# A hybrid decoder step on one core: second and last norm summed per token, output turned under a down projection in split products, first up weights loaded early

### What does this kernel compute?

```python
x = x + merge(h, oa, ob, w_gate, w_out_a, w_out_b, w_out)     # ends in (...) @ w_out, 1024 x 1024
u = rmsnorm(x, norm_ffn) @ w_up                               # 1024 -> 5632
c = causal 3-tap convolution of u per channel, plus bias
x = x + (silu(c_gate) * c_val) @ w_down                       # 2816 -> 1024
y = rmsnorm(x, norm_final)                                    # x * rsqrt(mean(x*x) + 1e-6) * gain
```

### Which lines change?

It does four things.

1. **Second norm in token order.** The squares of tile m-1 are multiplied on TensorE by one column of ones, right behind out tile m, three small float32 matmuls per tile (128, 32 and 128 tokens), giving three columns of sums with tokens on partitions. The root and the reciprocal work on 128x3. Three scaled identities times ones spread the result over the partitions of a PSUM bank, from which VectorE normalises. The low parts of x move from GpSimd to VectorE, and the first three up tiles are computed together, input tile by input tile.
2. **Early up weights.** The first group goes to a buffer of its own (`up0`) as soon as the gated mix is complete; groups 2 and 1 are loaded on SyncE's queue.
3. **Down projection in 16 pieces of split products** (11 input tiles by one output tile, 33 matmuls). ScalarE rounds weights and `ffT` to high parts, VectorE subtracts the weights' low parts, GpSimd those of `ffT` in 11 operations of 128x576.
4. **Output turned under it.** As each output tile is done, VectorE multiplies it by the gain, TensorE transposes it (three transposes) and adds its token sums (three small matmuls) after the next piece or so, and ScalarE copies it out. At the end only one factor per token is left to multiply in. Stores go out on SyncE's and ScalarE's queues.

The diff, cut to its core (`...` marks what is left out):

```diff
@@ sync
+            for c, tiles in ((2, 4), (1, 8)):
+                sp.wait_ge(mix_taken, 16 + tiles)
+                for hlf in range(2):
+                    sp.dma_start(slot_up(c % 2, hlf), w_up_v[:, :, hlf, 256 * c:256 * c + 256]).then_inc(w_in[c % 2], 16)
...
+            for n, dst in ((0, out["y_prompt"][0][0:P]), (2, out["y_sample"].rearrange("b t n -> (b t) n"))):
+                sp.wait_ge(y_out[n], 2)
+                sp.dma_start(dst, ynat[0:TOKENS[n][1], n, :]).then_inc(y_stored, 16)
@@ gpsimd
-            lower_stream(1)
-            for n, (t0, cnt) in enumerate(TOKENS):
...
+            for c in range(11):
+                pool.wait_ge(f_high, c + 1)
+                high = fhis[c // 4][:, 2 * (c % 4):2 * (c % 4) + 2, :]
+                nc.gpsimd.tensor_tensor(flo[:, 2 * c:2 * c + 2, :], ffT[:, 2 * c:2 * c + 2, :], high.bitcast(F32),
+                                        ALU.subtract).then_inc(f_split, 1)
@@ tensor
+            def token_sums(j):
+                pe.wait_ge(squared, j + 1)
+                for n in (0, 2, 1):
+                    t0, cnt = TOKENS[n]
+                    last = mm(ps[0:cnt, 7, n:n + 1], hT[:, j, t0:t0 + cnt], ones[:, 0:1], start=(j == n == 0),
+                              stop=(j == DT - 1 and n == 1))
+                return last
...
+                if m >= 1:
+                    token_sums(m - 1)
+            token_sums(DT - 1).then_inc(summed, 1)
+            pe.wait_ge(diag2_set, 3)
+            for n, (t0, cnt) in enumerate(TOKENS):
+                last = mm(ps[:, 7, t0:t0 + cnt], ones[0:cnt, :], diag2[0:cnt, n, 0:cnt], start=True, stop=True)
...
-            up(0)
+            for k in range(DT):
+                pe.wait_ge(x_split, DT + k + 1)
+                for q in range(3):
...
+            split_tile(3, whi, wlo, None).then_inc(tile_ready, 1)
...
+            def turn_y(m):
+                pe.wait_ge(y_made, m + 1)
+                if m >= 2:
+                    pe.wait_ge(y_copied, 2 * (m - 1))
+                for n, (t0, cnt) in enumerate(TOKENS):
+                    last = turn(ps[0:cnt, 4 + m % 2, n * P:n * P + P], yg[:, m, t0:t0 + cnt], ident)
                 last.then_inc(y_turned, 1)
+                pe.wait_ge(y_squared, m + 1)
+                for n in (0, 2, 1):
...
+            for p in range(16):
+                d, half, q = piece(p)
+                pe.wait_ge(f_split, 11 if half else 6)
+                pe.wait_ge(d_split, p + 1)
...
+                for k in range(11):
+                    f, opens, ends_it = 11 * half + k, half == k == 0, half == 1 and k == 10
+                    mm(bank, dhi[:, p % 3, k, :], fhi(f), start=opens, stop=False)
+                    mm(bank, dhi[:, p % 3, k, :], flo[:, f, :], start=False, stop=False)
+                    last = mm(bank, dlos[p % 3][:, k, :], fhi(f), start=False, stop=ends_it)
+                last.then_inc(tile_ready if half else half_used, 1)
+                if p >= 3 and p % 4 in (0, 3):
+                    m = p // 4 * 2 - (p % 4 == 0)
+                    turn_y(m)
+            turn_y(DT - 1).then_inc(y_summed, 1)
@@ scalar
-            act.wait_ge(tile_ready, T_OUT + 4)
-            load_up(0, 0)
+            act.wait_ge(mix_taken, 16)
+            for hlf in range(2):
+                act.dma_start(up0[:, hlf], w_up_v[:, :, hlf, 0:256]).then_inc(w_up0, 16)
...
+            def split_ff(c):
+                act.wait_ge(ff_done, 2 * c + 2)
+                copy(fhis[c // 4][:, 2 * (c % 4):2 * (c % 4) + 2, :], ffT[:, 2 * c:2 * c + 2, :]).then_inc(f_high, 1)
+            def upper_down(p):
+                d, half, q = piece(p)
+                if q == 0:
+                    act.wait_ge(w_in[1 - half], W_UP[1 - half] + 32 * 5 + 16 * (d + 1))
+                if p >= 3:
+                    wait_piece(act, p - 3)
+                copy(dhi[:, p % 3], piece_weights(p)).then_inc(d_high, 1)
@@ take_up
+                    if q == 2 and c >= 1:
+                        split_ff(c - 1)
...
+                    if c == 10 and q >= 2:
+                        upper_down(q - 2)
...
+            split_ff(10)
+            fn(small[:, 24:25], ones[:, 0:1], ACT.Sqrt)
...
+            for p in range(2, 16):
+                upper_down(p)
+                if p % 2 == 0:
+                    d, half, q = piece(p - 2)
+                    act.wait_ge(d_split, p)
+                    if d < 3:
+                        load(1 - half, slot11(1 - half), w_down_v[:, 11 * half:11 * half + 11, 256 * d + 256:256 * d + 512])
+                if p >= 5 and p % 4 in (1, 2):
+                    square_y(p // 4 * 2 - 2 + (p % 4 == 2))
+                if p >= 6 and p % 4 in (2, 3):
+                    copy_y(p // 4 * 2 - 2 + (p % 4 == 3))
+            square_y(6)
+            copy_y(6)
+            square_y(7)
+            act.wait_ge(y_meaned, 2)
+            fn(yrr, ysum, ACT.Sqrt).then_inc(y_rooted, 1)
+            act.wait_ge(y_root_set, 1)
+            fn(ynat[:, 1, 0:7 * P], ynat[:, 1, 0:7 * P], ACT.Copy, scale=yrr[:, 1:2]).then_inc(y_out[1], 1)
...
@@ vector
+            def norm_again(j):
+                v.scalar_tensor_tensor(out=hT[:, j, :], in0=xT[:, j, :], scalar=gcol[:, j, 1:2],
+                                       in1=ps[:, 7, 0:TOK], op0=ALU.mult, op1=ALU.mult).then_inc(normed, 1)
+            norm_again(0)
+            for j in range(DT):
+                if j + 1 < DT:
+                    norm_again(j + 1)
+                dve.wait_ge(x_high, DT + j + 1)
+                v.tensor_tensor(xlo[:, j, :], hT[:, j, :], xhi[:, j, :].bitcast(F32), ALU.subtract).then_inc(x_split, 1)
+            def lower_down(p):
+                dve.wait_ge(d_high, p + 1)
+                v.tensor_tensor(dlos[p % 3][:, :, :], piece_weights(p), dhi[:, p % 3].bitcast(F32), ALU.subtract
+                                ).then_inc(d_split, 1)
@@ convolve
+                    if c == 10 and q == 3:
+                        lower_down(0)
...
+            lower_down(1)
+            lower_down(2)
+            for p in range(16):
+                d, half, q = piece(p)
+                if half:
+                    m = 2 * d + q
+                    wait_piece(dve, p)
+                    v.tensor_tensor(xT[:, m, :], xT[:, m, :], ps[:, m % 4, 0:TOK], ALU.add).then_inc(down_taken, 1)
+                    dve.wait_ge(down_taken, m + 1)
+                    v.tensor_scalar(yg[:, m, :], xT[:, m, :], gcol[:, m, 2:3], None, ALU.mult).then_inc(y_made, 1)
+                if p + 3 < 16:
+                    lower_down(p + 3)
...
```

More of the change, by code:

```diff
@@ L346, in slot11, with fhi, piece, piece_weights @@
             return wbuf[:, s, 0:11 * 256].rearrange("p (k n) -> p k n", k=11)
+        sq = arena_k[:, 2304:2304 + DT * TOK].rearrange("p (m t) -> p m t", t=TOK)
+        yg = arena_k[:, 4784:4784 + DT * TOK].rearrange("p (m t) -> p m t", t=TOK)
+        ysum, yrr = small[:, 40:43], small[:, 44:47]
+        def fhi(k):
+            return fhis[k // 8][:, k % 8, :]
+        def piece(p):
+            return p // 4, p // 2 % 2, p % 2
+        def piece_weights(p):
+            d, half, q = piece(p)
+            return slot11(1 - half)[:, :, q * P:q * P + P]
+        def wait_piece(eng, p):
+            d, half, q = piece(p)
+            if half:
+                eng.wait_ge(tile_ready, T_DOWN + 2 * d + q + 1)
+            else:
+                eng.wait_ge(half_used, 2 * d + q + 1)
         block = ctx.enter_context(nc.Block())
@@ L515, in _ @@
             mm, turn = nc.tensor.matmul, nc.tensor.transpose
-            def sum_of_squares(use):
-                for j in range(DT):
-                    pe.wait_ge(squared, DT * (use - 1) + j + 1)
-                    last = mm(ps[:, 7, 0:TOK], ones[:, :], hT[:, j, :], start=(j == 0), stop=(j == DT - 1))
-                last.then_inc(summed, 1)
             def tile(bank, weights, moving, opens=True, stop=True, after=None, signal=normed):
@@ L803, in up @@
                     pe.wait_ge(w_split, c * 4 + q + 1)
-                    split_tile(q, whi, wlo, DT if first(c) and q == 0 else None).then_inc(tile_ready, 1)
+                    split_tile(q, whi, wlo, None).then_inc(tile_ready, 1)
             pe.wait_ge(mix_taken, 24)
-            up(0)
+            for k in range(DT):
+                pe.wait_ge(x_split, DT + k + 1)
+                for q in range(3):
+                    if k == 0:
+                        pe.wait_ge(w_split, q + 1)
+                    mm(ps[:, q, 0:TOK], whi[:, q, k, :], xhi[:, k, :], start=(k == 0), stop=False)
+                    mm(ps[:, q, 0:TOK], whi[:, q, k, :], xlo[:, k, :], start=False, stop=False)
+                    last = mm(ps[:, q, 0:TOK], wlo[:, q, k, :], xhi[:, k, :], start=False, stop=(k == DT - 1))
+                    if k == DT - 1:
+                        last.then_inc(tile_ready, 1)
@@ L1068, in _ @@
                 silu(c)
-            with act.Fori(0, 3) as d:
-                for half, s in ((0, 1), (1, 0)):
-                    if half == 0:
```

(26 more changed lines are left out.)

144 lines of the change are left out of this document (75 added, 69 removed).

### What does the profiler show before the change?

One profiled execution on the slowest core, in us unless ns is written; L12 is line 12 of the kernel. 1 busy time (PEld: TensorE's weight loads), 2 busy tenths in 40 slices (PEclk: granted clock), 3 DMA queues, 4 the chain that ended last, 5 costly groups with the idle time before them and its releaser, 6 DMA issues.

```text
span 698.1 us, 10227 instructions
## 1 busy us (share of the span) xinstructions
PE 608.2 (87%) x3752; PEld 487.3 (70%) x3752; DVE 357.0 (51%) x776; ACT 218.8 (31%) x496; POOL 53.1 (8%) x160
## 2 busy tenths in 40 slices
PE   5799998889869878989078999699999998999994
PEld 3799996655445544655036677599999997777773
DVE  4553564646567477685017413568787785000004
ACT  3364424412313123123310003366665764000111
POOL 1000006111211112111000000400000000000000
PEclk9999999998999899889579999799999999999997
DMA  8549758949989898991922233733563642434401
GB/s 264 214 145 341 282 183 308 362 163 382 310 293 375 312 342 287 339 375 56 400 67 55 83 129 109 240 120 121 171 190 120 193 130 83 107 107 141 165 0 68
DMA packets 102627, 141.97 MB, mean 203 GB/s; under 512 B 13101, under 2 KB 60345, under 8 KB 102588
## 3 DMA queue, kind: packets, MB, share of 16 engines
q1 hardware_dynamic: 49516, 74.50, 30.8%
q10 hardware_dynamic: 51968, 63.44, 27.1%
q0 software_dynamic: 1104, 3.54, 1.4%
HBM read 137.50 MB, written 6.32 MB: 206 GB/s over the span
## 4 chain that ended last, share of the span: by engine, by line
PE 70%; DVE 17%; DMA 5%; ACT 3%; issue 2%; SPq 2%; ACTq 0%; POOL 0%; DVEq 0%; POOLq 0%
PE ps L528 27%; PE ps L566 10%; PE ps L568 10%; PE ps L567 10%; DVE arena_k L1172 6%; PE ps L698 4%; SPq L395 2%; DMA wbuf<-in_w_in 2%; DMA arena_v<-in_cache_diff_v 1%; PE ps L733 1%; PE ps L742 1%; DMA wbuf<-in_w_up 1%; DVE arena_s L1398 1%; PE ps L838 1%; ACT arena_s L965 1%
## 5 line engine op out<-in xcount | busy, mean ns | idle before, releaser
L566 PE MATMUL ps<-xhi,whi 128*128 128x288 f32 x352 | 106.2, 302 | 5.7 <-POOL xlo L456 5.7
L567 PE MATMUL ps<-xlo,whi 128*128 128x288 f32 x352 | 104.7, 298 | 0.0
L568 PE MATMUL ps<-xhi,wlo 128*128 128x288 f32 x352 | 104.4, 297 | 0.0
L528 PE MATMUL ps<-arena_q,wbuf 128*128 128x288 f32 x352 | 87.3, 412 | 3.4 <-DVEq L1476 3.4
L528 PEld LDWEIGHTS ps<-arena_q,wbuf 128*128 128x128 f32 x352 | 67.9, 193 | 22.6 <-DVEq L1476 3.6
L528 PE MATMUL ps<-hT,wbuf 128*128 128x288 f32 x256 | 79.3, 473 | 0.5 <-ACT arena_q L942 0.5
L1172 DVE STREAM_TRANSPOSE arena_k<-arena_k 128x1024 f32<-128x1024 f32 x64 | 74.3, 1210 | 0.0
L566 PEld LDWEIGHTS ps<-xhi,whi 128*128 128x128 f32 x352 | 66.7, 189 | 7.2 <-issue 6.1
L528 PEld LDWEIGHTS ps<-hT,wbuf 128*128 128x128 f32 x256 | 56.4, 226 | 17.9 <-issue 0.7
L568 PEld LDWEIGHTS ps<-xhi,wlo 128*128 128x128 f32 x352 | 67.1, 191 | 0.0
L567 PEld LDWEIGHTS ps<-xlo,whi 128*128 128x128 f32 x352 | 67.1, 190 | 0.0
(11 more groups left out here) (207 smaller groups left out, 880.8 us busy)
## 6 DMA issues: line engine op xcount, KB each, us to landing
wbuf<-in_w_up ACTq DMA_DIRECT2D x22, 1024.0 KB, 7.7
arena_k<-in_cache_moba_k SPq DMA_DIRECT2D x64, 256.0 KB, 5.1
arena_k<-in_cache_diff_k SPq DMA_DIRECT2D x64, 256.0 KB, 5.8
arena_v<-in_cache_moba_v SPq DMA_DIRECT2D x64, 256.0 KB, 5.0
arena_v<-in_cache_diff_v SPq DMA_DIRECT2D x64, 256.0 KB, 6.6
wbuf<-in_w_down ACTq DMA_DIRECT2D x8, 1408.0 KB, 6.2
wbuf<-in_w_in ACTq DMA_DIRECT2D x5, 2048.0 KB, 16.3
wbuf<-in_w_gate ACTq DMA_DIRECT2D x8, 1024.0 KB, 8.3
```

What stands on the lines that cost most here:

```text
L528: last = mm(ps[:, bank, 0:TOK], w, x, start=(opens and k == 0), stop=(stop and k == len(moving) - 1))
L566: mm(ps[:, q, 0:TOK], high[:, q, k, :], xhi[:, k, :], start=(k == 0), stop=False)
L567: mm(ps[:, q, 0:TOK], high[:, q, k, :], xlo[:, k, :], start=False, stop=False)
L568: last = mm(ps[:, q, 0:TOK], low[:, q, k, :], xhi[:, k, :], start=False, stop=(k == DT - 1))
```

### How long did it take before?

| what | value |
|---|---|
| median of 3 runs | 697.37 us (695.13 to 698.51) |
| the profiled execution's own time | 699.89 us |
| its span, first to last instruction | 698.1 us |
| TensorE matmul busy | 608.2 us, 87% |
| VectorE / ScalarE / GpSimd busy | 51% / 31% / 8% |
| mean granted TensorE clock | 0.937 of full speed |

### Did it help?

Run time went down by 2.6%.

The changed kernel takes 678.87 us, the median of 4 runs (677.62 to 680.36), against 697.89 us for the kernel before in the same comparison: a ratio of 0.9736 with a 95% interval of 0.9702 to 0.9769, or 19.0 us less. Forecast were 680.1 us and faster. The profiled execution took 678.84 us with a span of 677.0 us.

What follows compares the result with a forecast made beforehand. TensorE was taken as the bound, with matmuls in flight for 87% of the span. Terms of -0.8, +0.7, -7.4 and -9.8 sum to -17.3 us, off the median 697.37 giving 680.1 us, range 673.5 to 690.

Steps and rivals of the forecast that it cites:

- Part A: Out projection to the end of the first up group: -0.8 us, bounds -3.0 to +4.4.
- I cost them at nothing: Casts and subtractions of the early up weights fit gaps between out tiles; loaded late, about 4 us of delay returns.
- Part B: The ten other up groups and the start of down: groups stay at TensorE's pace, down starts later, +0.7 us.
- right behind the last convolution step: Before down: VectorE splits the first down piece after the convolution ends at 590.4, taking 1.68 us, to 592.1.
- the point where row and rule differed: Start of down: GpSimd delays VectorE's L1165 by half a microsecond by the row; by whole-instruction exclusion, up to 1 us more.
- Part C: Down projection: split products 70.4 us, clock loss 1.7, six turns with sums 7.8; 79.9 against 87.3 us, -7.4.
- 29% of 592 to 594: Start of the old down stream: share at half clock, given as 1.2 us of 3.4 us at half speed.
- Part D: Tail after the last down product: 9.6 us instead of 19.4, -9.8, bounds -7.5 to -11.
- Dear small work: Rival: one-column products and transposes hold TensorE as long as plain instructions, giving 690.6 us; chance 0.12.
- The clock was not kept: Rival: small products between stages keep TensorE at full clock, 2.25 us back before up, 1.7 in down, 676.1 us; chance 0.13.
- Starved down weights: Rival: down loads land too late for TensorE; at 12 us landing time the kernel takes 706.7 us; chance 0.03.
- The early load: Rival: early up weights share transfers with the second w_out half, which arrives late; up to 5 us, 685 us; chance 0.05.

Runs made afterwards that it cites:

- norm by ones: The changed kernel with sums, root and reciprocal of the second norm made as before, by the matrix of ones: 677.60 us, ratio 0.9686.
- the two late loads: The changed kernel with the first up weights asked for after the fourth out tile, 691.25 us; the same with group 2's load waiting for all eight, 682.60 us.
- late, but alone: The changed kernel with first up weights asked for after the fourth out tile and group 2's load after all eight: 682.60 us, ratio 0.9786.

### Why the prediction held

**Part A, forecast -0.8, measured -2.64.** The mechanism was right, one term mis-sized: the small matmuls. L823's six instructions take 0.58 us, 0.097 each and not 0.13, so out tiles are 4.57 us apart and the out projection ends after 35.4 us, not 36.5. The chain to the first product took 6.65 us (forecast 6.5). Then the window of the group's start:

```profile
444.00:446.00 2.00, 2.00 (x13) 2.00 (x12) 2.00 (x6) 1.08 (x3) 0.00 (x0) 0.69 0.00 0
```

The clock rises within it, so the slow stretch was some 3 us and not 4.5, and from the group's first product to the next group's (442.25 to 456.41) it took 14.2 us instead of 15.05. The single edits split the -2.64: early weights -2.1 (before with early weights against before), three tiles together with low parts on VectorE -1.8 (norm by ones against that), token order +1.3 (changed against norm by ones). The step "I cost them at nothing" for the weights stood on the earlier issue, and the two late loads show its other side: 3.2 us if late, 13 if late beside another load.

**Part B, forecast +0.7, measured +0.59.** VectorE's split of the first piece sets the start of down, as said: its subtraction ends at 588.47, the first product starts at 588.58.

```profile
586.85 1.62 DVE L1550 TENSOR_TENSOR dlo<-wbuf,dhi 128x1408 fp32r<-128x1408 f32 x1
590.30 1.42 POOL L543 TENSOR_TENSOR flo<-arena_q,fhi 128x576 fp32r<-128x576 f32 x1 [6.30 <-ACT fhi L1096]
591.00 3.74 DVE L1550 TENSOR_TENSOR dlo<-wbuf,dhi 128x1408 fp32r<-128x1408 f32 x2
```

The second piece was split by 593.2 and the third by 594.74, and TensorE took them up at 594.56 and 598.95, so nothing waited for them. What I didn't see is that this wait could be avoided outright: the step "right behind the last convolution step" describes the program's order, not a need, and it cost 3.9 us and a slow stretch.

On the point where row and rule differed, the sources' durations (min/median/max in ns, when, forms) say:

```profile
L1558 DVE SCALAR_TENSOR_TENSOR arena_k<-arena_k,vnat x44: 522/534/1545, 454.6 to 585.8; 128x304 f32<-128x304 f32 x44
L1550 DVE TENSOR_TENSOR dlo<-wbuf,dhi x16: 1611/1625/2207, 586.9 to 654.0; 128x1408 fp32r<-128x1408 f32 x16
```

and the same two sources in the version with GpSimd's subtractions on VectorE:

```profile
L1559 DVE SCALAR_TENSOR_TENSOR arena_k<-arena_k,vnat x44: 525/534/537, 455.4 to 586.6; 128x304 f32<-128x304 f32 x44
L1545 DVE TENSOR_TENSOR dlo<-wbuf,dhi x16: 1584/1625/1626, 587.6 to 654.7; 128x1408 fp32r<-128x1408 f32 x16
```

A VectorE instruction of 0.53 us took up to 1.55 us, and L1550 2.21 instead of 1.63 for one instance, the one that runs beside GpSimd's last subtraction (590.30 to 591.72). Without GpSimd's work the longest are 0.54 and 1.63 us, so the lengthening is GpSimd's doing. The Trainium skill (SBUF — State Buffer, Who interferes with whom) says that such a pair excludes each other for whole instructions; the lengthening by up to 1.0 us agrees with that. It moved no end here, as the version with everything on VectorE shows (276.81 against 276.82 us).

**Part C, forecast -7.4, measured -9.14.** 528 products at 0.133 are 70.4 us and came so; with six turns and sums and the clock the stream took 78.17 us (588.58 to 666.75). The mis-sized term is again the small work. What a turn costs is read from the starts of the products around it:

```profile
607.62 0.30 PE L895 MATMUL ps<-fhi,dlo 128*128 128x288 f32 x1
608.68 0.38 PE L893 MATMUL ps<-fhi,dhi 128*128 128x288 f32 x1
608.90 0.29 PE L894 MATMUL ps<-flo,dhi 128*128 128x288 f32 x1
```

The starts are 1.06 and 0.22 us apart where 0.133 is the pace, so a turn costs 1.02 us, 0.1 more than the 0.33 + 0.58 of its own instructions: 6.1 us for six, not 7.8. A likely reason stands in the rows: the transposes' 0.18 us was read between 689.26 and 692.28 of the kernel before, where the clock reads 0.50 (688 to 690) and 0.55 (690 to 692), and was taken for a stream at full clock. The slow stretch cost 1.6 us, as forecast (1.7): the first piece took 5.98 us (588.58 to 594.56) and the second 4.39, and closing the pause gave the same 1.6. (The forecast's "29% of 592 to 594" should read 58%; its 1.2 us and the sum of 3.4 are right.) No product waited for a piece's low parts, a square or a load inside the stream: away from the turns and the slow stretch no two starts are more than 0.14 us apart.

**Part D, forecast 9.6 us, measured 10.25.** The last store is issued 5.0 us after the last product (forecast 5.3), and the span ends 5.3 us after the issue, where the row of before had 4.3:

```profile
671.73 0.36 SPq L488 DMA_DIRECT2D out_y_sample<-arena_s  x1
```

The scaling of 128x896 took 0.69 us (forecast 0.56). So -9.12 instead of -9.8. The forecast sets this part beside the turns of part C; taken together, they are worth 3.0 us (9.1 less in the tail, 6.1 more in the stream), and 0.4 of that is owed to the turning's place.

**The rivals.** Dear small work is excluded by 0.097 us per instruction. The clock was not kept, but this rival's mechanism exists: where the pause before down is closed, the clock stays at 1.00. Starved down weights are excluded by 6.3 us. The early load didn't delay the out weights, since the out tiles came at an even 4.57 us; the related collision did occur, in the version where two loads of 2 MB met. The sum of -17.3 was 3 us short of the traces' -20.3. The price of the small work makes up 2.8 of it (1.1 in A, 1.7 in C); 0.9 too much for the clock in A and 0.7 too little for the tail nearly cancel. That the forecast of 680.1 lies only 1.2 us from the median is thus in part luck: the median fell less than the traces' stages did.

### What carries over to other kernels?

Work moved under a stream of the bounding engine is only hidden if it is another engine's work; TensorE's own transposes and sums cost the same inside the stream as behind it, so make them fewer (add tiles up on an idle engine first) rather than moving them. A pause of the bounding engine between two stages is paid twice, by its length and by the slow clock behind it, and in both kernels here something that stands one place too late in VectorE's program was its whole cause: a semaphore before, the split of the first piece after. When a load is moved, look at what else is issued on the same event.

### What was not expected of the hardware?

- In the stream, small matmuls with one column start 0.097 us apart (six in 0.58 us) and transposes 0.11 (three in 0.33) at a clock of 1.00; the transposes behind the last product of the kernel before had 0.18 each at 0.50 to 0.55.
- Two loads of 2 MB issued together on two queues moved 279 GB/s in the first 8 us, where one alone moved 264, and the one waited for was complete after 15.15 us, while such a load alone took about 8 us (late, but alone: 418.38 to 426.46; before: 7.8).
- After the pause of 3.95 us the clock read 0.65 in the window in which work restarts, 0.50 in the next, and 0.99 in the one after.
